# One hybrid decoder layer on 8 cores: past keys as the stationary operand, squares summed on VectorE, inputs by partition, and other buffers for modulation weights and values

### What is the reference?

```python
mod = silu(c) @ w_mod + b_mod      # shift1, scale1, gate1, shift2, scale2, gate2
h = rmsnorm(x, g_mix) * (1 + scale1) + shift1
q, k, v, cb, cc, ch, ga, gb = split(h @ w_in)      # D_MODEL 2048, 16 heads of 128
# stick-breaking attention, strictly causal; the sample reads 128 pages of 128 positions
z = q.k / sqrt(128) + b_h
log_keep = where(causal, log_sigmoid(-z), 0)
w = where(causal, exp(log_sigmoid(z) + suffix_sum(log_keep)), 0)
o_attn = w @ v
o_conv = cb * causal_conv3(cc * ch)
merged = sigmoid(ga) * (o_attn @ w_attn_out) + sigmoid(gb) * (o_conv @ w_conv_out)
x = x + gate1 * (merged @ w_out)
h = rmsnorm(x, g_ffn) * (1 + scale2) + shift2
a, b = split(h @ w_ffn_in)         # D_FF 5632
x = x + gate2 * ((silu(a) * b) @ w_ffn_out)
y = rmsnorm(x, g_final)
```

### Which lines change?

Each past-key page becomes the stationary operand, 128 by 128 per head, with one column of the query moving. The scores lie with positions on the partitions, so the sums over positions are two fp32 matmuls per block of 16 pages, and the transposes are gone. The value of the sample token is computed as a column. In the second and third norm ScalarE squares, VectorE adds up 15 squares, and TensorE takes one fp32 and one bf16 set of three matmuls. The arrays x_own and x_oth lie by partition in memory. The first norm's statistics come after the sixth modulation tile instead of the tenth. Four modulation tiles leave the query stage for the gate stage, whose second half has three more slots for them, in the memory of the pages. The first eight value blocks have buffers of their own.

```diff
-MODS_AT = {1: [16], 3: [17], 5: [18], 6: [19], 7: [28], 8: [29], 9: [30, 31], 10: [32], 11: [33], 12: [34, 35], 13: [36], 14: [37],
-           15: [38, 39]}
+MODS_AT = {0: [16], 1: [17], 3: [18], 4: [19], 5: [24], 7: [25], 8: [26, 27], 9: [28, 29], 10: [30], 11: [31, 32], 12: [33, 34], 13: [35],
+           14: [36, 37], 15: [38, 39]}
...
-RING_G, RING_MOD, RING_AO, RING_CO = (0, 1), (2,), (5, 6, 7), (8, 9)
+RING_G, RING_MOD, RING_MOD_LATE, RING_AO, RING_CO = (0, 1), (2,), (2, 14, 15, 16), (5, 6, 7), (8, 9)
...
-        if i >= 6:
-            add("w_mod", 12 + 2 * i, 16, 256, FOUR)
-            add("w_mod", 13 + 2 * i, 16, 256, FOUR)
...
-            add("w_mod", m, 16, 256, RING_MOD)
+            add("w_mod", m, 16, 256, RING_MOD if c < MID else RING_MOD_LATE)
...
-        return r + [(("v", q, 16), 16, 117)]
+        return r + [(("vs", 2 * q + i), 16, 31) for i in range(2)]
...
+        vst_head = [mem(A0 + 1024 * i, [256], F32) for i in range(8)]
...
+            def stat_sum(tag, acc, sq, sbanks):
+
+                e.wait_ge(s_dve.h, s_dve.at("mean_f"))
+                e.wait_ge(s_dve.h, s_dve.at("acc", tag, KC - 2))
+                for n, (n0, nw) in enumerate(G3):
+                    claim(sbanks[n])
+                    e.matmul(banks[sbanks[n]][:, 0:nw], lhsT=mean_f, rhs=acc[:, n0:n0 + nw], start=True, stop=False)
+                e.wait_ge(s_act.h, s_act.at("sq", tag, KC - 1))
+                for n, (n0, nw) in enumerate(G3):
+                    ins = e.matmul(banks[sbanks[n]][:, 0:nw], lhsT=mean_b, rhs=sq[:, n0:n0 + nw], start=False, stop=True)
+                ins.then_inc(s_pe.h, s_pe.tick("stat", tag, KC - 1))
+                for b in sbanks:
+                    freed[b] = (s_act, ("ln", tag))
+
 
...
-                if i == 9:
+                if i == 5:
...
-                if c >= 12 and c % 2 == 0:
-                    mod(12 + c)
                 if c % 2:
                     done_with("w_q", c // 2)
-                if c >= 12 and c % 2:
-                    mod(12 + c)
                 if c in (7, 9):
...
+                elif kind == "vs":
+                    wv, col = wview(tile_at[("w_v", key[1] // 2)]), key[1] % 2
+                    for k in range(k0, k1):
+                        ins = e.matmul(banks[b][:, 0:1], lhsT=wv[:, k, col * 128:(col + 1) * 128], rhs=hT[:, k, NS:TOK],
                                        start=(k == 0), stop=(k == KC - 1))
...
-                        ins = e.matmul(banks[6][32 * j:32 * j + 32, m * 128:(m + 1) * 128], lhsT=qblk[:, h, :],
-                                       rhs=page[pg % NPG][:, h * 128:(h + 1) * 128], start=(h == 0), stop=(h == H - 1))
+                        ins = e.matmul(banks[6][:, h * 16 + i:h * 16 + i + 1],
+                                       lhsT=page[pg % NPG][:, h * 128:(h + 1) * 128], rhs=qs[:, h:h + 1], start=True, stop=True)
...
-                    ins = e.matmul(banks[b][:, 0:1], lhsT=m_before, rhs=Ss[:, 511:512], start=True, stop=(c == 0))
-                    if c:
-                        ins = e.matmul(banks[b][:, 0:1], lhsT=m_all, rhs=cum, start=False, stop=True)
-                    ins.then_inc(s_pe.h, s_pe.tick(*op))
-                    freed[b] = (s_dve, ("ncar", c))
-                elif op[0] == "turn":
-                    c = op[1]
-                    e.wait_ge(s_dve.h, s_dve.at("Ws", c))
-                    b = bank(op)
-                    pb = bk(b).bitcast(BF16)
-                    for m in range(4):
-                        ins = e.transpose(out=pb[:, m * 128:(m + 1) * 128], in_=Ws[:, m * 128:(m + 1) * 128], identity=ident_b)
-                    ins.then_inc(s_pe.h, s_pe.tick(*op))
-                    freed[b] = (s_dve, ("wsb", c))
+                    e.matmul(banks[b][:, 0:256], lhsT=tri_f, rhs=LKs[:, :, 1:17], start=True, stop=False)
+                    e.matmul(banks[b][:, 0:256], lhsT=ones_f, rhs=Ps[:, :, 0:16], start=False, stop=True).then_inc(s_pe.h, s_pe.tick(*op))
+                    freed[b] = (s_act, ("XSs", c))
                 else:
                     c, i = op[1:]
...
-                        ins = e.matmul(banks[7][32 * jj:32 * jj + 32, :], lhsT=wsb[c % 2][:, m * 128 + 32 * j:m * 128 + 32 * j + 32],
+                        ins = e.matmul(banks[7][32 * jj:32 * jj + 32, :], lhsT=Ws[c % 2].rearrange("p a b -> p (a b)")[:, 16 * i:16 * i + 32],
...
-                if c >= 1:
-                    e.wait_ge(s_act.h, s_act.at("sq", "n2", c - 1))
-                    stat("n2", c - 1, sq2[(c - 1) % 2], [5, 6, 7], G3)
-            e.wait_ge(s_act.h, s_act.at("sq", "n2", KC - 1))
-            stat("n2", KC - 1, sq2[(KC - 1) % 2], [5, 6, 7], G3)
+            stat_sum("n2", acc2, sq2, [5, 6, 7])
...
-                        if r >= 2:
+                        if r >= 10:
                             e.wait_ge(s_v[r % 2].h, s_v[r % 2].at(r - 2))
-                        rows = 1 if tb == 16 else 128
-                        e.tensor_copy(out=vst[r % 2][0:rows, :], in_=banks[b][0:rows, 0:256]).then_inc(
-                            s_dve.h, s_dve.tick(*(key if tb == 16 else ("vst", q, tb))))
+                        e.tensor_copy(out=vst_head[r] if r < 8 else vst[r % 2], in_=banks[b][:, 0:256]).then_inc(s_dve.h, s_dve.tick("vst", q, tb))
...
+                    e.tensor_tensor(out=Zs, in0=banks[6][:, 0:256].rearrange("p (a b) -> p a b", a=16),
+                                    in1=bias_kp, op=ALU.add).then_inc(s_dve.h, s_dve.tick("Zs", c))
...
+                    e.tensor_tensor_scan(out=Ps.rearrange("p a b -> p (a b)"), data0=keep.rearrange("p a b -> p (a b)"),
+                                         data1=LKs.rearrange("p a b -> p (a b)"), initial=0.0, op0=ALU.mult, op1=ALU.add).then_inc(
                         s_dve.h, s_dve.tick("scan", c))
...
+            def add_square(sqf, acc, tag, c):
+                if 1 <= c < KC - 1:
+                    e.wait_ge(s_act.h, s_act.at("sq", tag, c))
+                    if c > 1:
+                        after("acc", tag, c - 1)
+                    e.tensor_tensor(out=acc, in0=acc, in1=sqf[c % 2], op=ALU.add).then_inc(s_dve.h, s_dve.tick("acc", tag, c))
...
+                elif r[0] == "sample_end":
+                    e.wait_ge(s_pe.h, s_pe.at("V", 7, 15))
+                    for j in range(len(tiles)):
+                        if slot_of[j] >= 14 and not prevs[j]:
+                            load_weights(j, False)
...
-                    e.dma_start(out=dst[:, 4 * i:4 * i + 4, :], in_=T["x_own"][512 * i:512 * (i + 1), :].rearrange("(k p) t -> p k t", p=128)).then_inc(
+                    e.dma_start(out=dst[:, 4 * i:4 * i + 4, :].rearrange("p k t -> p (k t)"), in_=T["x_own"][:, 4 * TOK * i:4 * TOK * (i + 1)]).then_inc(
...
-                e.dma_start(out=xq[hb], in_=T["x_oth"][:, hb * 512:(hb + 1) * 512].rearrange("(k p) t -> p k t", p=128)).then_inc(
+                e.dma_start(out=xq[hb].rearrange("p k t -> p (k t)"), in_=T["x_oth"][hb]).then_inc(
...
-    ("x_own", [2048, TOK], F32), ("x_oth", [2048, 1024], F32), ("consts", [128, NCONST], F32),
+    ("x_own", [128, 16 * TOK], F32), ("x_oth", [2, 128, 16 * 512], F32), ("consts", [128, NCONST], F32),
```

More of the change, by code:

```diff
@@ L170, in vgroups @@
             r += [(("v", q, tb), 16, 117), (("v", q, 8 + tb), 16, 117)]
-        return r + [(("v", q, 16), 16, 117)]
+        return r + [(("vs", 2 * q + i), 16, 31) for i in range(2)]
     pairs = [kgroups(2 * q) + vgroups(q) + kgroups(2 * q + 1) for q in range(8)]
-    other = [g for g in pairs[0] if (g[0][0] == "k" and g[0][2] >= 3) or (g[0][0] == "v" and 8 <= g[0][2] < 16)]
+    other = [g for g in pairs[0] if (g[0][0] == "k" and g[0][2] >= 3) or (g[0][0] == "v" and g[0][2] >= 8)]
     pairs[0] = [g for g in pairs[0] if g not in other] + other
@@ L199, in take @@
             n -= 1
-            while sops and sops[0][0] in ("carry", "turn"):
+            while sops and sops[0][0] == "carry":
                 r.append(sops.pop(0))
@@ L309, in build_core_program @@
         vst = [mem(A0 + 14336 + 1024 * i, [256], F32) for i in range(2)]
+        vst_head = [mem(A0 + 1024 * i, [256], F32) for i in range(8)]
         page = [mem(PG0 + 4096 * i, [2048], BF16) for i in range(NPG)]
-        Es, LKs, Ss = (mem(SM0 + 2048 * i, [512], F32) for i in range(3))
-        Ws, wsb = mem(SM0 + 2048, [512], BF16), [mem(SM0 + 6144 + 1024 * i, [512], BF16) for i in range(2)]
-        oacc = Es
+        Zs, Es, XSs = (mem(SM0 + 1024 * i, [16, 16], F32) for i in range(3))
+        LKs, Ps = (mem(SM0 + 3072 + 1088 * i, [16, 17], F32) for i in range(2))
+        Ws = [mem(SM0 + 5248 + 576 * i, [17, 16], BF16) for i in range(2)]
+        bias_kp = mem(SM0 + 6400, [16, 16], F32)
+        oacc = mem(SM0, [512], F32)
         oconvT = mem(HO0, [8, TOK], BF16)
@@ L322, in build_core_program @@
         hT2 = mergedT
-        sq2, rstd2 = [mem(PG0 + 2052 * i, [TOK], BF16) for i in range(2)], mem(PG0 + 4104, [TOK], F32)
```

(71 more changed lines are left out.)

110 lines of the change are left out of this document (46 added, 64 removed).

### Where does the old version spend its time?

One profiled execution on the slowest core, in us unless ns is written; L12 is line 12 of the kernel. 1 busy time (PEld: TensorE's weight loads), 2 busy tenths in 40 slices (PEclk: granted clock), 3 DMA queues, 4 the chain that ended last, 5 costly groups with the idle time before them and its releaser, 6 DMA issues.

```text
span 3040.1 us, 55644 instructions; the slowest of 8 cores (3026.6 to 3040.1 us)
## 1 busy us (share of the span) xinstructions
PE 2736.5 (90%) x21270; PEld 1795.0 (59%) x21270; DVE 786.7 (26%) x1613; ACT 868.8 (29%) x1643; POOL 373.5 (12%) x507
## 2 busy tenths in 40 slices
PE   1299799999999999999999887889999999999993
PEld 0166565665665665556666555556666666666662
DVE  0133144444444443433112111231111111111113
ACT  1224056666666666610111000132001000010121
POOL 1001122222222222211110000000000000000000
PEclk9699899999999999999999889999999999999996
DMA  9977699999999999998876767665564344343335
GB/s 185 189 183 112 120 152 159 151 164 161 163 160 159 153 167 165 154 155 140 137 126 116 121 114 143 157 119 91 106 110 79 69 89 85 70 81 60 67 58 111
DMA packets 92143, 387.68 MB, mean 128 GB/s; under 512 B 9704, under 2 KB 18160, under 8 KB 72432
## 3 DMA queue, kind: packets, MB, share of 16 engines
q0 software_dynamic: 69120, 333.48, 67.8%
q1 hardware_dynamic: 22768, 50.65, 6.0%
HBM read 692.33 MB, written 25.21 MB: 236 GB/s over the span
## 4 chain that ended last, share of the span: by engine, by line
PE 85%; DMA 6%; another core or an unknown queue 3%; DVE 2%; ACT 2%; issue 1%; DVEq 0%; ACTq 0%; SPq 0%; POOL 0%; POOLq 0%
PE bank L435 50%; PE bank L518 7%; PE bank L511 7%; PE bank L526 5%; PE bank L553 4%; DMA arena<-w_mod 2%; PE bank L637 2%; PE bank L648 2%; PE bank L610 2%; PE bank L634 2%; PE bank L586 1%; DMA v_own<-arena 1%; DMA arena<-x_own 1%; DMA arena<-cache_v,arena 1%
## 5 line engine op out<-in xcount | busy, mean ns | idle before, releaser
L435 PE MATMUL bank<-arena 128*128 128x342 bf16 (+2 forms) x10384 | 1531.2, 309 | 2.1 <-DVE arena L1239 2.1
L435 PEld LDWEIGHTS bank<-arena 128*128 128x128 bf16 x10384 | 1005.5, 97 | 510.0 <-issue 6.8
L518 PE MATMUL bank<-arena 128*128 128x256 bf16 (+1 forms) x2176 | 300.1, 274 | 10.1 <-DVE arena L1045 3.5
L511 PE MATMUL bank<-arena 128*128 128x512 bf16 (+2 forms) x1280 | 280.1, 342 | 21.5 <-DVE arena L1010 13.1
L1144 DVE TENSOR_TENSOR arena<-arena 128x512 bf16<-128x512 f32 (+3 forms) x384 | 212.9, 555 | 276.3 <-ACT arena L877 230.1
L877 ACT ACTIVATE arena<-bank 128x512 bf16<-128x512 f32 (+3 forms) x384 | 188.3, 490 | 275.5 <-PE bank L637 154.2
L936 ACT ACTIVATE arena<-bank 128x342 f32<-128x342 f32 x132 | 60.2, 457 | 699.3 <-PE bank L435 699.3
L862 ACT ACTIVATE arena<-bank,arena 128x512 f32<-128x512 f32 (+3 forms) x384 | 221.4, 576 | 118.3 <-PE bank L610 98.6
L518 PEld LDWEIGHTS bank<-arena 128*128 128x128 bf16 (+1 forms) x2176 | 200.2, 97 | 82.3 <-issue 30.9
L867 ACT ACTIVATE arena<-arena 128x512 bf16<-128x512 f32 (+3 forms) x384 | 201.5, 525 | 37.5 <-ACT arena L862 2.6
L1239 DVE TENSOR_TENSOR arena<-bank,arena 128x342 bf16<-128x342 f32 x132 | 68.0, 516 | 543.1 <-PE bank L435 540.1
(11 more groups left out here) (131 smaller groups left out, 1578.0 us busy)
## 6 DMA issues: line engine op xcount, KB each, us to landing
arena<-w_mod POOLq DMA_DIRECT2D x48, 1024.0 KB, 61.1
arena<-w_fi POOLq DMA_DIRECT2D x44, 1024.0 KB, 9.7
arena<-w_fo POOLq DMA_DIRECT2D x32, 704.0 KB, 6.2
arena<-x_own SPq DMA_DIRECT2D x8, 2050.0 KB, 53.0
arena<-w_g POOLq DMA_DIRECT2D x16, 1024.0 KB
arena<-w_ao POOLq DMA_DIRECT2D x24, 512.0 KB, 5.8
k_own<-arena SPq DMA_DIRECT2D x16, 512.5 KB
y_own<-arena SPq DMA_DIRECT2D x16, 512.5 KB, 19.2
```

Source lines behind the costliest of these rows:

```text
L435: ins = e.matmul(banks[b][:, 0:nw], lhsT=wv[:, k, col * 128:(col + 1) * 128], rhs=src[:, k, n0:n0 + nw], start=(k == 0), stop=(k == nk - 1))
L511: ins = e.matmul(banks[b][:, 0:nw], lhsT=wv[:, k, (h % 2) * 128:(h % 2 + 1) * 128], rhs=src[:, k, n0:n0 + nw], start=(k == 0), stop=(k == ...
L518: ins = e.matmul(banks[b][0:tn, 0:256], lhsT=src[:, k, t0:t0 + tn], rhs=wv[:, k, :], start=(k == 0), stop=(k == KC - 1))
```

### What were the times without the change?

| what | value |
|---|---|
| median of 3 | 3037.63 us (3036.45 to 3512.05) |
| profiled execution | 3041.66 us |
| its span, slowest core (all cores) | 3040.1 us (3026.6 to 3040.1) |
| TensorE busy | 2736.5 us, 90% |
| VectorE, ScalarE, GpSimd busy | 786.7, 868.8, 373.5 us |
| DMA | 387.68 MB, mean 128 GB/s |
| mean granted TensorE clock of the cores | 0.966 to 0.968 |

### What did the forecast say?

TensorE, busy for 90% of the span, was taken to bound the kernel. Terms 70 + 10 + 9 + 50 + 11 + 18 + 20 = 188 us gave 2850; 15 us taken back gave 2865 us, between 2820 and 2925.

### Faster or slower?

Faster: a run takes 4.7% less time than it did.

The changed kernel takes 2895.59 us (median of four runs, 2887.87 to 2900.82). Its ratio to the kernel before is 0.9532 with a 95% interval of 0.9492 to 0.9572, so it is 4.7% faster; against 3037.63 us that is 142 us. The profiled execution took 2887.87 us, its span is 2886.3 us on core 7 (3040.1 us on core 0 before). Executions in which a part of the cores ran at a clearly lower clock are left out of every comparison, and for the one run whose cores 4 to 7 showed it in every execution, cores 0 to 3 are compared.

What follows compares the result with a forecast made beforehand.

Steps and rivals of the forecast that it cites:

- The forecast of 50 us here: Gate stage: TensorE sat 56.4 us before modulation matmuls sharing one slot; three more slots should give back 50 us.
- The charge of 15 us for the DMA engines: Attention stage: 15 us taken back from the summed gain, as DMA engines near full may not deliver pages faster.
- 80 us for the faster sample attention: Attention stage: 70 us less for past-key pages plus 10 us less for the sample's value row.
- Past keys as weights: Past-key pages: 2048 matmuls go from 67 ns to about 30 ns each, about 70 us less if pages arrive faster.
- 10 for the value row: Sample's value row: falls from 18.7 us to 256 matmuls at 30 ns, 10 us less.
- The modulation tiles out of the query stage: Query stage: the modulation matmul there waited 10.8 us and goes, counted as 11 us.
- The buffers for value blocks: Value stores after the query stage held the chain 13.2 us in the first piece; eight head buffers return some 18 us.
- The start: Start of the kernel: if the new layout brings x sooner, normalizing runs beside the modulation loads, an estimated 20 us.
- The norms' statistics: Two late norms: 90 of 96 statistics matmuls go, 14 us, against six fp32 ones, 9 us net.
- The way to no gain at all: Whole kernel: DMA already the limit, TensorE's savings return as page and weight waits, end about 3045 us; within 2%: 0.04.
- nine tenths from the start to past the middle: DMA row of the profile before the change: slices read as standing at nine tenths over that part of the span.

### Why was the prediction right in direction and missed in its terms?

The forecast was 2865 us, 172 us less; measured were 2895.59 us and 142. The measured time lies in the range of 2820 to 2925, but several terms were off, and their errors in part cancel; that part is luck. "The head" below is the stretch from the first key projection to the first score matmul of the prompt's attention, and the attention stage reaches from there to the last value matmul.

**The main cause, stated outright.** Two things carry the gain. First, four instead of one slot for the modulation weights in the second half of the gate stage: the stage went from 478.5 to 419.6 us, 59 us. With one slot alone put back into the changed kernel it took 538.1 us, as the new schedule sends three more tiles through it, and the kernel 2985 to 3001. The forecast of 50 us here was right and a little small: there were 56.4 us of waits, and TensorE's granted clock fell after them, to 0.89 on average from 1700 to 1900 us; over the gate stage it was 0.94 and is 1.00 now. Second, the faster sample attention: with the sample's old matmuls put back the kernel took 2920.7 and 2944.4 us. The first is 35 us more than the changed kernel, by the ratios to the kernel before; in the second the slowest core also ran at a granted clock of 0.85 while the queries were projected, and a core that did not had an attention stage 30 us longer than the changed kernel's. The head adds 33 us, the start 15, the two norms 12. The stretches of the two profiled executions add up to 154 us and not 142, as the changed kernel's profiled execution, 2887.87 us, was the fastest of four.

**The charge of 15 us for the DMA engines: the step that failed.** The forecast credited 80 us for the faster sample attention and took back 15, as the DMA engines stood near full. That was named and priced far too low. With page loads of half the bytes the attention stage took 838 us, and with whole pages 889 to 898, so whole pages cost 50 to 59 us in the profiled execution of the changed kernel. Other executions with the same attention stage had 863 to 901 us, a cost of 25 to 63 us; all of it is above 15. In the profiled one, by its slowest core, TensorE waited 39.7 us for pages, where it had waited 0.4, and the same matmuls took 14.3 us more, at a granted clock of 0.97 instead of 0.99. So the stage became 34 us shorter, and not 65.

The kernel before was no witness of the limit: with half the page bytes its attention stage took 929.0 us, unchanged, although its DMA share fell from 1.00 to 0.59. A share of 1.00 did not say that TensorE was waiting for DMA. How little was left can be seen from the rate: 159 GB/s with TensorE setting the time. A stage 91 us shorter would have asked for 176 GB/s (159 times 929 over 838). The changed kernel's slowest core got 164, and the best core of any run with whole pages 171, in 863 us. The 176 could have been worked out beforehand, and that it lay well above the 159 of a stage with a DMA share of 1.00; the 171 could not. What exactly holds the rate, the DMA engines, the memory or the six page slots, no run separates.

The Trainium skill, "DMA: Bandwidth & Descriptors", section Bandwidth, puts the memory's side at about 358 GB/s for a core when its neighbour streams too. The loads read fp32 and write bf16 (the page of the kernel before counts 692 MB read for 388 MB moved), so 164 to 171 GB/s moved are an estimate of some 328 to 342 read, near that figure; no run here changed the bytes read alone.

**Past keys as weights, forecast 70 us of TensorE time, with 10 for the value row.** The mechanism was right and the size too small. A page takes 0.41 us instead of 1.00, and the entry into a matmul with 32 weight columns, 0.09 us a page, went as well: for the 111 key pages in the attention stage that is 66 and 10 us, and the value row gave 9. With half the page bytes the stage is 838 us against 929, which is 91 us for all parts of the change in it; about 6 of them were not taken apart. The forecast's own figures, 67 and 30 ns a matmul, would have given 76 us over the 2048 matmuls and not 70.

By the Trainium skill, "TensorE: Matmul & The Clock Gate", section LDWEIGHTS, a weight load takes about its columns over 1.2 in ns, 107 ns for 128 columns. If nothing overlapped, that would be an estimate of 1.7 us a page of 16 heads. The length of one load is near it in this trace, recorded with 96 ns, but the loads overlap: load and matmul pairs follow one another every 25 ns (16 in 0.54 us, 0.163 of it the last one's own length).

**The modulation tiles out of the query stage, forecast 11 us: wrong.** The 10.79 us in the chain of waits was the length of the transfer, of which TensorE had stood 3.8 us. The query stretch took 128.6 us and takes 130.5: four tiles' matmuls and that wait are gone, but TensorE waited 6.5 us inside it for query weights, and its granted clock there was 0.96 instead of 0.98.

**The buffers for value blocks, forecast 18 us: mostly another carrier.** The head lost 32.6 us, but with the two old buffers put back it grew only some 7 us, from 64.4 to 71.5. The form of the keys is 4.7 more (69.1 us with the old one). Some 20 us stay open. They may go with the page bytes, as half pages in the old kernel shortened its head from 96.9 to 74.2 us; that is argued and not shown.

**The start, forecast 20 us: 15 measured, on the mechanism forecast and for a smaller part.** The layout brought the last of x at 62.5 instead of 122.9 us, but the first query matmul moved only 7 to 12 us, as a query tile then arrives last. The other 5 us or so were not isolated; the earlier place of the statistics changed with them. With the layout alone undone the kernel took 2886.3 and 2897.2 us, no more than with it. In the changed kernel the DMA engines are at nine tenths or more from about 7 us until the first query matmul, which points to the bytes as what sets the start now; no run cut them. The Trainium skill, "DMA: Bandwidth & Descriptors", section Queues, rings and completion order, says that an engine takes turns between queues by packet; the trace agrees in so far as x came in fewer and larger packets (880 packets on its queue until 145 us, 2400 with rows) and was there sooner.

**The norms' statistics, forecast 9 us: about right.** The feed-forward stretch lost 6.3 us and the output projection's 6.2, and the last one grew by 1.9; the six new fp32 matmuls, recorded as twelve, cost 4.1 us in all. The two norms were not undone alone.

The way to no gain at all that was named, DMA at its limit, did happen in part: pages were waited for, but that took back 50 to 59 of 91 us in the attention stage and nothing in the gate stage, where TensorE's waits had been for a slot: with three more slots they are gone, at a higher rate, 147 GB/s after against 129 before. The prediction read the DMA row as nine tenths from the start to past the middle; it stands so in slices 1, 2 and 6 to 18, and the gate stage, at six to eight tenths, had room.

### What carries over to other kernels?

Before crediting a faster compute engine in a stage whose DMA share is near 1, scale the stage's GB/s by the old over the new length (here 176) and compare it with the highest rate that the stage's own kind of load has reached (here 171); a run with half the bytes, in the old and the new kernel, tells what the stage takes without that limit. Waits for weights that share a single slot add up: with one slot instead of four, six waits for 1 MB tiles cost 107 us, the longest 40.8. Price a wait by the engine's idle time, never by the length of the transfer in the chain, and buffers by what reaches the bounding engine.

### What was not expected of the hardware?

A weight load of 128 columns with one moving column runs every 25 ns, faster than the 30 ns that the modulation matmuls, with two, had on average, so that the products of 16 heads with a vector are done in 0.41 us. Entering a matmul whose weights have only 32 columns cost 0.09 us more than entering one with 128, for key pages before the change and for value pages before and after it. Page waits differ between executions and cores by more than most of the terms here: with two value buffers the attention stage was 867.5 us on core 0 and 901.2 on core 2 of one execution.
